# RG-LRU steps advanced in pairs, with four u buffers and neighbouring Sqrts, in a hybrid decoder trunk on eight cores

## The chip, the cores and the metric

The kernel runs on one Trainium2 chip, on 8 NeuronCores. Each core does the same program on its own share: one prompt sequence of 2048 tokens with 16 meta tokens ahead of it, and 16 of the 128 sample sequences with 4 new tokens each. Weights are the same for all cores, and nothing passes between cores. The metric is the device time of the slowest core, in microseconds (us). "PE" is TensorE, "DVE" VectorE, "ACT" ScalarE, "POOL" GpSimd and "SP" SyncE; a line such as L464 is a line of the kernel before.

## What is computed

Four layers follow each other. In each, one projection `w_in` gives q, k, v, the input `xb` of a recurrent branch and its gate; windowed attention and the recurrent branch run on their parts; their normalised results are joined, projected by `w_out`, added to x after a norm, and a SwiGLU layer follows. The recurrent branch is what the change is about:

```python
def rg_lru(xb, conv_prefix, h0, conv_w, conv_b, w_a, b_a, w_i, b_i, lam):
    ...
    for j in range(CONV_W):
        u = u + xc[:, j:j + L] * conv_w[j].astype(xb.dtype)
    ...
    r = jax.nn.sigmoid(...ub @ w_a... + b_a)
    ig = jax.nn.sigmoid(...ub @ w_i... + b_i)
    log_a = LRU_C * r * jax.nn.log_sigmoid(lam.astype(jnp.float32))
    a = jnp.exp(log_a)
    bt = jnp.sqrt(-jnp.expm1(2.0 * log_a)) * ig * u.astype(jnp.float32)
    def step(h, ab):
        a_t, b_t = ab
        h = a_t * h + b_t
        return h, h
    ...
    o_lru = h_seq * jax.nn.gelu(gate, approximate=True)
```

## The kernel before, in words

The program goes over the tokens in two passes: s=0 (64 sample tokens, 16 meta tokens and 1024 prompt tokens, in column tiles of 80, 512 and 512) and s=1 (1024 prompt tokens, two tiles of 512). In each pass it goes through the four layers. All instructions are issued in one program order to in-order engine queues; a small scheduler class puts a semaphore wait wherever an instruction reads or overwrites what another engine wrote or still reads. It keeps one record per named buffer, so a buffer that is written again makes the writer wait for its last readers.

The stage of a layer that matters here (called the LRU stage below) lies between the gate projections and the attention. Four things run in it side by side. PE does six pairs of projections, each for all tiles of the pass: q in four pairs and k in two, each pair giving a plain and a rotated half (the loop over `nqk`; 16 matmuls for one tile of one pair, in two PSUM banks). Four banks serve in rotation, so the third tile of a pair needs the banks of the first one back. They are given back by a multiply on DVE (L607, writes `tmpa`) and a copy on ACT (L609, writes `tmpb`); POOL finishes the rotary embedding from these (L610, L612), with two `tmpa`/`tmpb` buffers in turn. After the six pairs comes the projection of v.

Before each pair, the kernel advances the recurrence by some steps. A step is one channel chunk (four of them) of one tile: 12 steps in s=0, of which the first four are 80 columns wide, and 8 steps in s=1. Step k has four parts, each a function:

- `lru_pre(k)`: the convolution into `u32`: one ACT pass (L461) and three DVE passes (L464).
- `lru_cast(k)`: `u32` to bf16 in `u16`, on ACT (L469).
- `lru_A(k)`: two small PE matmuls (L477, banks 4 and 5), two Tanh (L479 into `lt1`, L481 into `lt2`) and an Exp (L483 into `lt3`) on ACT, a DVE pass (L485), and Sqrt on ACT (L487 into `lt1`).
- `lru_B(k)`: a DVE product (L495), a POOL product (L497), the scan on DVE (L513, over `lt3`, `lt1`, into `lt2`), a one-column copy on POOL (L516) and the product with the gate on POOL (L521).

There are two sets of `lt1`, `lt2`, `lt3`, taken by the parity of k, and three `u32` and `u16` buffers taken by k modulo 3, all in one arena that the attention uses afterwards. So `lru_A(k + 2)` overwrites what `lru_B(k)` reads. One advance in the kernel before issues, for step k: pre(k+2), A(k+1), B(k), cast(k+2). The count of steps is spread over the six pairs: 2 each in s=0, and 1, 1, 2, 1, 1, 2 in s=1. Ahead of the first pair stand pre(0), cast(0), pre(1), cast(1), A(0).

ACT needs another function table for Sqrt than for Tanh and Exp; the compiler puts an ACT_TABLE_LOAD where the table changes, and the profile lists it under the line that it serves.

Of the kernel before, what the change touches and what calls it, by code (L numbers as in the profile page):

```python
# [7 lines left out]
BF16 = mybir.dt.bfloat16  # L8
# [152 lines left out]
def build_program():  # L161
# [34 lines left out]
    with contextlib.ExitStack() as st:  # L196
        S = Sched(nc, st)
# [5 lines left out]
        act = sb("act", [128, 8, TMAX], BF16)  # L203
# [44 lines left out]
        lt = [[av(1536 * i + 512 * j, 512) for j in range(3)] for i in range(2)]  # L248
        u32 = [av(3072 + 512 * i, 512) for i in range(3)]
        u16 = [av(4608 + 256 * i, 256, BF16) for i in range(3)]  # L250
        fsc = sb("fsc", [128, 2])
# [15 lines left out]
        def pk(i):  # L267
# [10 lines left out]
             reads=["prm"], writes=["prm"])  # L278
# [133 lines left out]
        def main_passes():  # L412
          for s in range(2):
# [12 lines left out]
              for l in range(DEPTH):  # L426
# [17 lines left out]
                  def lru_pre(k, lo_, hi_, c):  # L444
                      n = hi_ - lo_
                      uu, ub = u32[k % 3], u16[k % 3]
                      uk, ubk = ("u32", k % 3), ("u16", k % 3)
                      cw = lambda j: prm[:, l, 40 + 4 * c + j:41 + 4 * c + j]
# [18 lines left out]
                  def lru_cast(k, lo_, hi_, c):  # L467
                      n = hi_ - lo_
                      S.op("act", lambda e: e.copy(u16[k % 3][:, 0:n], u32[k % 3][:, 0:n]), reads=[("u32", k % 3)], writes=[("u16", k % 3)])  # L469

                  def lru_A(k, lo_, hi_, c):
                      n = hi_ - lo_
                      lt1, lt2, lt3 = lt[k % 2]
                      k1, k2, k3 = ("lt1", k % 2), ("lt2", k % 2), ("lt3", k % 2)
                      ub, ubk = u16[k % 3], ("u16", k % 3)
                      for wi, bank in ((0, 4), (1, 5)):
                          S.op("pe", lambda e, wi=wi, bank=bank: e.matmul(P[bank][:, 0:n], lhsT=lw[:, wi, c, :], rhs=ub[:, 0:n], start=True, stop=True),  # L477
                               reads=[("wl", 0), ubk], writes=[pk(bank)])
                      S.op("act", lambda e: e.activation(lt1[:, 0:n], P[4][:, 0:n], AF.Tanh, scale=0.5, bias=c8[:, l, 16 + c:17 + c]),  # L479
                           reads=[pk(4), "c8"], writes=[k1])  # L480
                      S.op("act", lambda e: e.activation(lt2[:, 0:n], P[5][:, 0:n], AF.Tanh, scale=0.5, bias=c8[:, l, 20 + c:21 + c]),  # L481
                           reads=[pk(5), "c8"], writes=[k2])
                      S.op("act", lambda e: e.activation(lt3[:, 0:n], lt1[:, 0:n], AF.Exp, scale=c8[:, l, 8 + c:9 + c], bias=c8[:, l, 8 + c:9 + c]),  # L483
                           reads=[k1, "c8"], writes=[k3])
                      S.op("dve", lambda e: e.scalar_tensor_tensor(lt1[:, 0:n], lt3[:, 0:n], 1.0, lt3[:, 0:n], ALU.min, ALU.mult),  # L485
                           reads=[k3, k1], writes=[k1])
                      S.op("act", lambda e: e.activation(lt1[:, 0:n], lt1[:, 0:n], AF.Sqrt, scale=-0.25, bias=q25[:]),  # L487
                           reads=[k1, "q25"], writes=[k1])

                  def lru_B(k, lo_, hi_, c):  # L490
                      n = hi_ - lo_
                      lt1, lt2, lt3 = lt[k % 2]
                      k1, k2, k3 = ("lt1", k % 2), ("lt2", k % 2), ("lt3", k % 2)
                      uu, uk = u32[k % 3], ("u32", k % 3)
                      S.op("dve", lambda e: e.scalar_tensor_tensor(lt2[:, 0:n], lt2[:, 0:n], 1.0, uu[:, 0:n], ALU.add, ALU.mult),  # L495
# [591 lines left out]
```

How the kernel before makes its waits and increments, by code:

```python
    def _need(self, eng, deps):  # L51
        e = self.engs[eng]
        kn = self.known[eng]
        for tl, v in deps.items():
            if v <= 0 or kn.get(tl, 0) >= v:
                continue
            if tl == eng:
                if eng == "pe" or eng == "sp" or v > self.cnt[eng]:
                    continue
            else:
                assert v <= self.cnt[tl], ("wait on un-issued event", eng, tl, v, self.cnt[tl])
            e.wait_ge(self.sem[tl], v)
            kn[tl] = v
# [36 lines left out]
    def op(self, eng, fn, reads=(), writes=(), inc=True):  # L100
        self._need(eng, self._collect(reads, writes, eng))
        ins = fn(self.engs[eng])
        ticket = self.cnt[eng] + 1
        if inc:
            ins.then_inc(self.sem[eng], 1)
            self.cnt[eng] = ticket
        self._record((eng, ticket), reads, writes)
        return ins
# [1 line left out]
    def dma(self, q, out, in_, reads=(), writes=()):  # L110
        pre = "w" if q == "pool" else "d"
        ch = "%s%d" % (pre, self.dma_rr[pre])
        self.dma_rr[pre] = (self.dma_rr[pre] + 1) % self.n_dma
        deps = self._collect(reads, writes)
        if self.cnt[ch] > 0:
            deps[ch] = max(deps.get(ch, 0), self.cnt[ch])
        self._need(q, deps)
        ins = self.engs[q].dma_start(out=out, in_=in_)
        self.cnt[ch] += 16
        ins.then_inc(self.sem[ch], 16)
        self._record((ch, self.cnt[ch]), reads, writes)
        return ins
```

## Time and profile before

| what | us |
|---|---|
| profiled execution, its own time | 4828.49 |
| its span, on the slowest core (core 2) | 4827.4 |
| spans of the eight cores | 4789.7 to 4827.4 |
| two timed runs | 4868.97 and 5106.87 |
| median of these two | 4987.92 |

The page of the profile gives the busy time of each engine over the span, groups of like instructions by source line with the idle time just before them and what ended it, and, for any stretch, the instructions in order of time. A row of the timeline has the start, the duration, the engine, the line and operation, the names it writes and reads, how many instructions were merged into the row, and in square brackets the idle time before it and what released it. All rows below are of core 2.

### The profile page before, as it was taken

What the parts mean: (1) busy time and instruction counts of PE and PEld (TensorE: products, weight loads), DVE (VectorE), ACT (ScalarE), POOL (GpSimd) and SP (SyncE); (2) the same over time, 40 slices, a digit from 0 to 9 for tenths busy, and PEclk for the clock granted to TensorE, in tenths of its full rate; (3) what the DMA queues carried; (4) which work ended last, traced back from release to release, by engine and by line L of the source; (5) the groups of instructions that cost most, each with busy time, mean ns of one, the idle gap of its engine ahead of it and who ended that gap; (6) DMA issues with size and microseconds to landing.
All of it is one profiled execution on the core that took longest, in us unless ns stands there. A gap on an engine that the chain in (4) does not pass through costs nothing.

```text
span 4827.4 us, 61247 instructions; the slowest of 8 cores (4789.7 to 4827.4 us)
## 1 busy us (share of the span) xinstructions
PE 3668.9 (76%) x18520; PEld 1593.2 (33%) x18520; DVE 1850.9 (38%) x3170; ACT 1875.1 (39%) x3420; POOL 1313.7 (27%) x1687
## 2 busy tenths in 40 slices
PE   4568985579964799756896668976798668976797
PEld 2223432234422244322342223432243223422243
DVE  2544145441344421453413453136413543146413
ACT  4543236442254521454321553136412553145411
POOL 1503124221134121350312323125212413125212
PEclk8768987579976699875898778987799878987799
DMA  5223421314323054211343213522153214512153
GB/s 103 29 31 58 69 47 23 44 31 69 47 44 34 18 79 66 34 29 15 51 71 91 59 24 58 79 39 37 22 77 46 48 20 67 78 31 37 27 77 77
DMA packets 178573, 239.80 MB, mean 50 GB/s; under 512 B 76880, under 2 KB 79440, under 8 KB 178000
## 3 DMA queue, kind: packets, MB, share of 16 engines
q0 software_dynamic: 129312, 205.77, 28.4%
q1 hardware_dynamic: 48944, 30.12, 2.4%
q8 instruction: 160, 2.62, 0.2%
q14 instruction: 157, 1.29, 0.1%
HBM read 431.16 MB, written 18.51 MB: 93 GB/s over the span
## 4 chain that ended last, share of the span: by engine, by line
PE 58%; ACT 11%; DVE 10%; issue 8%; POOL 6%; DMA 4%; SPq 1%; ACTq 0%; DVEq 0%; POOLq 0%
PE P L345 50%; POOL x L382 3%; DVE tmpa L380 3%; PE P L693 3%; DVE arena L464 2%; PE P L361 2%; ACT sq L359 2%; DMA arena<-cache_v 1%; ACT arena L701 1%; DMA x<-xT_in 1%; POOL arena L497 1%; ACT arena L702 1%; DVE arena L485 1%; PE P L655 1%; ACT arena L661 1%
## 5 line engine op out<-in xcount | busy, mean ns | idle before, releaser
L345 PE MATMUL P<-act,wsl 128*128 128x512 bf16 (+1 forms) x11520 | 2218.3, 357 | 105.0 <-ACT tmpb L609 31.6
L345 PEld LDWEIGHTS P<-act,wsl 128*128 128x128 bf16 x11520 | 1028.4, 103 | 1284.6 <-issue 276.5
L906 DVE TENSOR_TENSOR H<-P,tmpb 128x512 bf16<-128x512 f32 (+1 forms) x440 | 262.3, 601 | 1307.5 <-PE P L345 1138.6
L382 POOL TENSOR_TENSOR x<-x,tmpa 128x512 f32<-128x512 f32 (+1 forms) x320 | 390.9, 1240 | 1262.2 <-DVE tmpa L380 1075.7
L345 PE MATMUL P<-H,wsl 128*128 128x512 bf16 (+1 forms) x3520 | 647.3, 347 | 16.2 <-DMA wsl<-w_down_u 16.2
L904 ACT ACTIVATE tmpb<-P 128x512 f32<-128x512 f32 (+1 forms) x440 | 231.2, 526 | 1008.7 <-PE P L345 1008.6
L361 PE MATMUL P<-sq,ones 128*128 128x512 bf16 (+1 forms) x720 | 290.3, 445 | 368.2 <-ACT sq L359 350.1
L345 PEld LDWEIGHTS P<-H,wsl 128*128 128x128 bf16 x3520 | 303.5, 99 | 352.9 <-issue 27.6
L380 DVE SCALAR_TENSOR_TENSOR tmpa<-F,prm_sb,rstd 128x512 f32<-128x512 f32 (+1 forms) x320 | 287.9, 933 | 257.0 <-POOL x L382 127.4
L359 ACT ACTIVATE sq<-F 128x512 bf16<-128x512 f32 (+1 forms) x400 | 193.3, 548 | 343.2 <-PE P L361 204.6
L464 DVE SCALAR_TENSOR_TENSOR arena<-F,prm_sb,arena 128x512 f32<-128x512 f32 (+1 forms) x240 | 246.5, 1027 | 202.7 <-ACT arena L461 185.1
L477 PE MATMUL P<-arena,wl 128*128 128x512 bf16 (+1 forms) x160 | 56.6, 436 | 331.5 <-ACT arena L469 305.8
L118 POOL DMA_DIRECT2D wsl<-w_gate_u x176 | 94.4, 536 | 722.1 <-PE P L345 722.1
L361 PEld LDWEIGHTS P<-sq,ones 128*128 128x128 bf16 x720 | 69.7, 100 | 584.4 <-issue 569.0
L372 DVE SCALAR_TENSOR_TENSOR act<-x,prm_sb,rstd 128x512 bf16<-128x512 f32 (+1 forms) x320 | 217.6, 750 | 75.3 <-DMA rope_sb<-rope 37.7
L359 ACT ACTIVATE sq<-x 128x512 bf16<-128x512 f32 (+1 forms) x320 | 156.3, 547 | 165.6 <-DMA x<-xT_in 71.4
L707 DVE TENSOR_TENSOR arena<-P,arena 64x256 f32<-64x256 f32 (+1 forms) x272 | 111.0, 408 | 189.3 <-ACT arena L702 154.9
L497 POOL TENSOR_TENSOR arena<-arena 128x512 f32<-128x512 f32 (+1 forms) x80 | 86.5, 1082 | 331.3 <-DVE arena L495 201.4
L916 ACT COPY F<-P 128x80 f32<-128x80 f32 (+1 forms) x160 | 79.5, 515 | 249.8 <-PE P L345 249.8
L118 POOL DMA_DIRECT2D wsl<-w_down_u x128 | 67.7, 529 | 392.7 <-PE P L345 392.7
L118 POOL DMA_DIRECT2D wsl<-w_up_u x176 | 94.4, 536 | 281.2 <-PE P L345 271.1
L918 DVE TENSOR_TENSOR F<-P,F 128x512 f32<-128x512 f32 (+1 forms) x160 | 93.0, 597 | 173.9 <-PE P L345 166.5
(134 smaller groups left out, 3281.1 us busy)
## 6 DMA issues: line engine op xcount, KB each, us to landing
wsl<-w_gate_u POOLq DMA_DIRECT2D x176, 256.0 KB, 3.9
wsl<-w_up_u POOLq DMA_DIRECT2D x176, 256.0 KB, 4.7
wsl<-w_down_u POOLq DMA_DIRECT2D x128, 352.0 KB, 5.5
wsl<-w_in_u POOLq DMA_DIRECT2D x168, 256.0 KB, 4.8
wsl<-w_out_u POOLq DMA_DIRECT2D x64, 256.0 KB, 4.7
x<-xT_in SPq DMA_DIRECT2D x32, 256.0 KB, 13.1
yT<-x SPq DMA_DIRECT2D x16, 512.0 KB, 2.7
sk_old<-cache_k SPq DMA_DIRECT2D x4, 992.0 KB, 7.2
```

The costliest lines, as they stand in the source:

```text
L118: ins = self.engs[q].dma_start(out=out, in_=in_)
L345: S.op("pe", lambda e, lt=lt, rh=rh, j=j: e.matmul(out_ap, lhsT=lt, rhs=rh, start=(j == 0), stop=(j == n - 1)), reads=rk, writes=[out_key] ...
L359: S.op("act", lambda e, c=c, sqt=sqt: e.activation(sqt[:, 0:n], src[:, ch0 + c, lo_:hi_], AF.Square), reads=akeys(src_name, [ch0 + c], s, ...
L361: S.op("pe", lambda e, c=c, sqt=sqt: e.matmul(P[bank][:, 0:n], lhsT=ones[:], rhs=sqt[:, 0:n], start=(c == 0), stop=(c == nch - 1)), reads= ...
L372: S.op("dve", lambda e: e.scalar_tensor_tensor(act[:, c, lo_:hi_], x[:, c, lo_:hi_], prm[:, l, gcol + c:gcol + c + 1], rs, ALU.mult, ALU.m ...
L380: S.op("dve", lambda e: e.scalar_tensor_tensor(tmpa[j][:, 0:n], F1[:, c, lo_:hi_], prm[:, l, gcol + c:gcol + c + 1], rs, ALU.mult, ALU.mul ...
L382: S.op("pool", lambda e: e.tensor_tensor(x[:, c, lo_:hi_], x[:, c, lo_:hi_], tmpa[j][:, 0:n], ALU.add), reads=akeys("x", [c], s, lo_, hi_) ...
L464: S.op("dve", lambda e, j=j: e.scalar_tensor_tensor(uu[:, p0:n], F1[:, XB0 + c, xl - 3 + j:xl - 3 + j + npr], cw(j), uu[:, p0:n], ALU.mult ...
L497: S.op("pool", lambda e: e.tensor_tensor(lt1[:, 0:n], lt1[:, 0:n], lt2[:, 0:n], ALU.mult), reads=[k1, k2], writes=[k1])
L693: S.op("pe", lambda e, lt=lt, outp=outp, kb=kb, nk=nk, last=last: e.matmul(outp, lhsT=lt, rhs=pt[0:nk, :, kb, :, 0:nq], start=(kb == 0), s ...
L904: S.op("act", lambda e: e.activation(tmpb[j][:, 0:n], P[bg_][:, 0:n], AF.Silu), reads=[pk(bg_)], writes=[("tmpb", j)])
L906: S.op("dve", lambda e: e.tensor_tensor(H[:, c, lo_:hi_], P[bu_][:, 0:n], tmpb[j][:, 0:n], ALU.mult), reads=[pk(bu_), ("tmpb", j)], writes ...
```

## The change

It does three things. The `u32` and `u16` buffers become four each. Sqrt is taken out of `lru_A` into a function of its own, `lru_A2`. An advance now takes two steps at a time, j and j+1, in the order pre(j+2), pre(j+3); B(j), cast(j+2), A(j+2); B(j+1), cast(j+3), A(j+3); A2(j+2), A2(j+3). The start of the stage is pre(0), pre(1), cast(0), A(0), cast(1), A(1), A2(0), A2(1). The sets of `lt1`, `lt2`, `lt3` stay two. In s=1 an advance of one step becomes one of two, and the next, which finds nothing to do, is left out, so that pairs 1, 3, 4 and 6 carry an advance there.

```diff
-        u32 = [av(3072 + 512 * i, 512) for i in range(3)]
-        u16 = [av(4608 + 256 * i, 256, BF16) for i in range(3)]
+        u32 = [av(3072 + 512 * i, 512) for i in range(4)]
+        u16 = [av(5120 + 256 * i, 256, BF16) for i in range(4)]
...
+                  def lru_A2(k, lo_, hi_, c):
+                      n = hi_ - lo_
+                      lt1 = lt[k % 2][0]
+                      k1 = ("lt1", k % 2)
                       S.op("act", lambda e: e.activation(lt1[:, 0:n], lt1[:, 0:n], AF.Sqrt, scale=-0.25, bias=q25[:]),
                            reads=[k1, "q25"], writes=[k1])
...
-                      for _ in range(nsteps):
-                          k = lstate["k"]
...
-                          if k + 2 < len(lsteps):
-                              lru_pre(k + 2, *lsteps[k + 2])
-                          if k + 1 < len(lsteps):
-                              lru_A(k + 1, *lsteps[k + 1])
-                          lru_B(k, lo_, hi_, c)
-                          if k + 2 < len(lsteps):
-                              lru_cast(k + 2, *lsteps[k + 2])
-                          lstate["k"] = k + 1
+                      ns = len(lsteps)
+                      while nsteps > 0 and lstate["k"] < ns:
+                          j = lstate["k"]
+                          for d in (2, 3):
+                              if j + d < ns:
+                                  lru_pre(j + d, *lsteps[j + d])
+                          for d in (0, 1):
+                              if j + d < ns:
+                                  lru_B(j + d, *lsteps[j + d])
+                              if j + d + 2 < ns:
+                                  lru_cast(j + d + 2, *lsteps[j + d + 2])
+                                  lru_A(j + d + 2, *lsteps[j + d + 2])
+                          for d in (2, 3):
+                              if j + d < ns:
+                                  lru_A2(j + d, *lsteps[j + d])
+                          lstate["k"] = min(j + 2, ns)
+                          nsteps -= 2
...
                   lru_pre(0, *lsteps[0])
+                  lru_pre(1, *lsteps[1])
                   lru_cast(0, *lsteps[0])
-                  lru_pre(1, *lsteps[1])
+                  lru_A(0, *lsteps[0])
                   lru_cast(1, *lsteps[1])
-                  lru_A(0, *lsteps[0])
+                  lru_A(1, *lsteps[1])
+                  lru_A2(0, *lsteps[0])
+                  lru_A2(1, *lsteps[1])
```

On DVE, between the rotary products of two pairs of s=0 whose steps are 512 columns wide, the kernel before has these rows (L464 convolution, L485 the pass ahead of Sqrt, L495 the product of B, L513 the scan, L607 the rotary products):

```order
L464 SCALAR_TENSOR_TENSOR arena<-F,prm_sb,arena 128x512 x3
L485 SCALAR_TENSOR_TENSOR arena<-arena 128x512
L495 SCALAR_TENSOR_TENSOR arena<-arena 128x512
L513 SCALAR_TENSOR_TENSOR arena<-arena,hl 128x512
L464 SCALAR_TENSOR_TENSOR arena<-F,prm_sb,arena 128x512 x3
L485 SCALAR_TENSOR_TENSOR arena<-arena 128x512
L495 SCALAR_TENSOR_TENSOR arena<-arena 128x512
L513 SCALAR_TENSOR_TENSOR arena<-arena,hl 128x512
L607 TENSOR_TENSOR tmpa<-P,rope_sb 128x80
```

And the changed kernel these, at the same place (there L500 is the old L495, L518 the old L513, L619 the old L607):

```order
L464 SCALAR_TENSOR_TENSOR arena<-F,prm_sb,arena 128x512 x6
L500 SCALAR_TENSOR_TENSOR arena<-arena 128x512
L518 SCALAR_TENSOR_TENSOR arena<-arena,hl 128x512
L485 SCALAR_TENSOR_TENSOR arena<-arena 128x512
L500 SCALAR_TENSOR_TENSOR arena<-arena 128x512
L518 SCALAR_TENSOR_TENSOR arena<-arena,hl 128x512
L485 SCALAR_TENSOR_TENSOR arena<-arena 128x512
L619 TENSOR_TENSOR tmpa<-P,rope_sb 128x80
```

The six convolution passes now stand together at the head, and each L485 has moved from ahead of a B product and scan to behind them. On ACT, the same place before (L461 first pass of the convolution, L469 the cast, L479 and L481 Tanh, L483 Exp, L487 Sqrt, L609 the copies that free the banks):

```order
L461 ACTIVATE arena<-F,prm_sb 128x512
L479 ACTIVATE arena<-P,c 128x512
L481 ACTIVATE arena<-P,c 128x512
L483 ACTIVATE arena<-arena,c 128x512
L487 ACTIVATE arena<-arena,q 128x512
L469 CAST arena<-arena 128x512
L461 ACTIVATE arena<-F,prm_sb 128x512
L479 ACTIVATE arena<-P,c 128x512
L481 ACTIVATE arena<-P,c 128x512
L483 ACTIVATE arena<-arena,c 128x512
L487 ACTIVATE arena<-arena,q 128x512
L469 CAST arena<-arena 128x512
```

And in the changed kernel (L492 is the old L487, L621 the old L609):

```order
L461 ACTIVATE arena<-F,prm_sb 128x512 x2
L469 CAST arena<-arena 128x512
L479 ACTIVATE arena<-P,c 128x512
L481 ACTIVATE arena<-P,c 128x512
L483 ACTIVATE arena<-arena,c 128x512
L469 CAST arena<-arena 128x512
L479 ACTIVATE arena<-P,c 128x512
L481 ACTIVATE arena<-P,c 128x512
L483 ACTIVATE arena<-arena,c 128x512
L492 ACTIVATE arena<-arena,q 128x512 x2
L621 COPY tmpb<-P 128x80
```

The first Tanh of a pair of steps has moved behind a cast, and both Sqrts stand next to each other, directly ahead of the copies that free the banks. On PE, the four small matmuls of a pair of steps stand ahead of the projections as before.

## Rows read from the trace of the kernel before

**Rows 1.** The page: the span, and PE busy over it (us, share, instructions).
```profile
span 4827.4 us, 61247 instructions; the slowest of 8 cores (4789.7 to 4827.4 us)
PE 3668.9 (76%) x18520; PEld 1593.2 (33%) x18520; DVE 1850.9 (38%) x3170; ACT 1875.1 (39%) x3420; POOL 1313.7 (27%) x1687
```

**Rows 2.** Groups by line: count, busy us, mean ns, idle us before, and releasers.
```profile
L477 PE MATMUL P<-arena,wl 128*128 128x512 bf16 (+1 forms) x160 | 56.6, 436 | 331.5 <-ACT arena L469 305.8 <-ACT arena L479 25.7
...
L487 ACT ACT_TABLE_LOAD x80 | 102.6, 1283 | 145.0 <-DVE arena L485 145.0
L479 ACT ACT_TABLE_LOAD x72 | 92.4, 1283 | 19.9 <-DVE arena L513 16.2 <-PE P L477 2.5
```

**Rows 3.** Timeline of PE, one round of s=0, layer 1.
```profile
809.55 1.01 PE L477 MATMUL P<-arena,wl 128*128 128x512 bf16 x2 [10.07 <-ACT arena L469]
810.36 5.85 PE L345 MATMUL P<-act,wsl 128*128 128x80 bf16 x32
817.41 3.61 PE L345 MATMUL P<-act,wsl 128*128 128x512 bf16 x16 [1.20 <-ACT tmpb L609]
```

**Rows 4.** Timeline of DVE, the same round.
```profile
801.12 5.08 DVE L464 SCALAR_TENSOR_TENSOR arena<-F,prm_sb,arena 128x512 f32<-128x512 f32 x3 [0.70 <-ACT arena L461]
806.13 0.68 DVE L485 SCALAR_TENSOR_TENSOR arena<-arena 128x512 f32<-128x512 f32 x1
806.73 0.68 DVE L495 SCALAR_TENSOR_TENSOR arena<-arena 128x512 f32<-128x512 f32 x1
808.99 1.28 DVE L513 TENSOR_TENSOR_SCAN arena<-arena,hl 128x512 f32<-128x512 f32 x1 [1.58 <-POOL arena L497]
...
813.85 0.69 DVE L485 SCALAR_TENSOR_TENSOR arena<-arena 128x512 f32<-128x512 f32 x1 [0.19 <-ACT arena L483]
...
816.72 1.28 DVE L513 TENSOR_TENSOR_SCAN arena<-arena,hl 128x512 f32<-128x512 f32 x1 [1.58 <-POOL arena L497]
...
821.66 0.69 DVE L607 TENSOR_TENSOR tmpa<-P,rope_sb 128x512 f32<-128x512 f32 x1 [2.92 <-POOL H L612]
823.06 1.74 DVE L464 SCALAR_TENSOR_TENSOR arena<-F,prm_sb,arena 128x512 f32<-128x512 f32 x1 [0.70 <-ACT arena L461]
```

**Rows 5.** Timeline of ACT, the same round.
```profile
810.41 1.28 ACT L479 ACT_TABLE_LOAD   x1 [0.28 <-DVE arena L513]
...
812.35 0.69 ACT L481 ACTIVATE arena<-P,c 128x512 f32<-128x512 f32 x1
...
814.62 1.28 ACT L487 ACT_TABLE_LOAD   x1 [0.88 <-DVE arena L485]
815.91 0.72 ACT L487 ACTIVATE arena<-arena,q 128x512 f32<-128x512 f32 x1
816.54 0.60 ACT L469 CAST arena<-arena 128x512 bf16<-128x512 f32 x1
817.05 0.70 ACT L609 COPY tmpb<-P 128x80 f32<-128x80 f32 x2
```

**Rows 6.** Timeline of POOL, the same round.
```profile
804.19 1.47 POOL L612 TENSOR_TENSOR H<-tmpb,tmpa 128x512 bf16<-128x512 f32 x1 [0.20 <-POOL tmpb L610]
...
818.28 1.27 POOL L521 TENSOR_TENSOR F<-arena,F 128x512 f32<-128x512 f32 x1
```

**Rows 7.** Timeline, where other rounds of the same stage begin and end.
```profile
780.15 4.08 DVE L464 SCALAR_TENSOR_TENSOR arena<-F,prm_sb,arena 128x512 f32<-128x512 f32 x3
...
843.87 0.69 DVE L607 TENSOR_TENSOR tmpa<-P,rope_sb 128x512 f32<-128x512 f32 x1 [3.20 <-POOL kv L617]
...
857.85 3.31 PE L345 MATMUL P<-act,wsl 128*128 128x512 bf16 x8 [3.83 <-DVE tmpa L607]
```

**Rows 8.** Timeline of the LRU stage of s=1, layer 1: its beginning and its end.
```profile
3246.53 2.46 DVE L464 SCALAR_TENSOR_TENSOR arena<-F,prm_sb,arena 128x512 f32<-128x512 f32 x3 [28.19 <-ACT arena L461]
...
3255.37 8.24 PE L345 MATMUL P<-act,wsl 128*128 128x512 bf16 x32
...
3342.09 5.36 PE L345 MATMUL P<-wsl,act 128*128 128x128 bf16 x56 [9.28 <-DVE tmpa L607]
```

More of the change, by code:

```diff
@@ L258, in build_program @@
                     + [("pTc", h, g) for h in range(2) for g in range(4)] + [("pTn", h) for h in range(2)] + ["esr"])
-        LRU_KEYS = ([(nm, i) for nm in ("lt1", "lt2", "lt3") for i in range(2)] + [(nm, i) for nm in ("u32", "u16") for i in range(3)])
+        LRU_KEYS = ([(nm, i) for nm in ("lt1", "lt2", "lt3") for i in range(2)] + [(nm, i) for nm in ("u32", "u16") for i in range(4)])
         def fence(wait_keys, set_keys):
@@ L445, in lru_pre @@
                       n = hi_ - lo_
-                      uu, ub = u32[k % 3], u16[k % 3]
-                      uk, ubk = ("u32", k % 3), ("u16", k % 3)
+                      uu, ub = u32[k % 4], u16[k % 4]
+                      uk, ubk = ("u32", k % 4), ("u16", k % 4)
                       cw = lambda j: prm[:, l, 40 + 4 * c + j:41 + 4 * c + j]
@@ L468, in lru_cast @@
                       n = hi_ - lo_
-                      S.op("act", lambda e: e.copy(u16[k % 3][:, 0:n], u32[k % 3][:, 0:n]), reads=[("u32", k % 3)], writes=[("u16", k % 3)])
+                      S.op("act", lambda e: e.copy(u16[k % 4][:, 0:n], u32[k % 4][:, 0:n]), reads=[("u32", k % 4)], writes=[("u16", k % 4)])
                   def lru_A(k, lo_, hi_, c):
@@ L474, in lru_A @@
                       k1, k2, k3 = ("lt1", k % 2), ("lt2", k % 2), ("lt3", k % 2)
-                      ub, ubk = u16[k % 3], ("u16", k % 3)
+                      ub, ubk = u16[k % 4], ("u16", k % 4)
                       for wi, bank in ((0, 4), (1, 5)):
@@ L493, in lru_B @@
                       k1, k2, k3 = ("lt1", k % 2), ("lt2", k % 2), ("lt3", k % 2)
-                      uu, uk = u32[k % 3], ("u32", k % 3)
+                      uu, uk = u32[k % 4], ("u32", k % 4)
                       S.op("dve", lambda e: e.scalar_tensor_tensor(lt2[:, 0:n], lt2[:, 0:n], 1.0, uu[:, 0:n], ALU.add, ALU.mult),
@@ L541, in lru_advance @@
                   def lru_advance(nsteps):
-                      for _ in range(nsteps):
-                          k = lstate["k"]
-                          if k >= len(lsteps):
-                              return
-                          lo_, hi_, c = lsteps[k]
-                          if k + 2 < len(lsteps):
-                              lru_pre(k + 2, *lsteps[k + 2])
-                          if k + 1 < len(lsteps):
-                              lru_A(k + 1, *lsteps[k + 1])
-                          lru_B(k, lo_, hi_, c)
-                          if k + 2 < len(lsteps):
-                              lru_cast(k + 2, *lsteps[k + 2])
-                          lstate["k"] = k + 1
+                      ns = len(lsteps)
[15 more added lines that the diff above has]
+                          nsteps -= 2
                   def inproj_fm(uidx):
```

## The prediction, made blind

> **What bounds the kernel now.** I read the page first: PE is busy for 76% of 4827.4 us [rows 1], so a change that leaves PE's work alone can only act where PE waits. The groups by line show such a place: the small matmuls of `lru_A` (L477) have 331.5 us of idle PE ahead of them, 305.8 of it ended by the cast on ACT [rows 2]. Then I read one round of s=0 in order of time, engine by engine. By a round I mean the work from the first convolution pass on DVE (L464) after the rotary products of one pair to the same point one pair later; here 801.12 to 823.06, so 21.94 us [rows 4]. In it PE waits 10.07 us for the cast, does the projections, waits 1.20 us for the copy on ACT that frees its banks, and ends with 3.61 us for the third tile [rows 3]. PE is therefore not the bound of a round: a chain over DVE, POOL and ACT is. On DVE stand two convolutions, two scans that wait for POOL's product, and the rotary products that wait for POOL again [rows 4]. What the change is worth is read from this chain.
>
> **What it removes.** Of the 80 table loads for Sqrt and 72 for the first Tanh after it [rows 2], pairing leaves 6 and 5 in a layer of s=0 and 4 and 3 in one of s=1, 72 in all over the four layers; so 80 loads of 1.283 us go, 103 us of ACT time. Most of it is not on the chain. In the round above, two of the four loads stand where ACT would otherwise wait for DVE, and ACT is busy for well under the round.
>
> **What it moves, and the wait that comes with it.** There are still two sets of `lt1` to `lt3`. In the old order A(k+1) needed nothing of B(k), which works on the other set; its Tanhs and Exp ran beside the convolution of k+2. In the new order both A(j+2) and A(j+3) overwrite the sets of B(j) and B(j+1), and these B now stand in the same advance, behind six convolution passes. So the first Tanh of j+2 waits for the scan of j. That this wait is real in this kernel the old round shows where it has the same pair: the table load ahead of a Tanh begins 0.28 us after ACT is idle, released by the scan [rows 5]. Behind the waiting Tanh on ACT stand the cast of j+3, the Tanhs and Exp of j+3, both Sqrts and all copies that free banks; PE's matmuls for j+3 wait for that cast, and every projection of the next pair stands behind them.
>
> **A full round, step by step** (512 columns, s=0; zero is the start of the first L464):
> - Six convolution passes. Beside POOL's rotary work three took 5.08, so 1.69 each [rows 4]; with POOL idle three took 2.46, so 0.82 each [rows 8]. POOL was busy until 805.66 [rows 6], 4.5 us into the old round; in the new one it starts its rotary work earlier against the rotary products, and I take 2.8. That is 1.7 passes at the slow rate and 4.3 at 0.82: 6.4 us. The ends are 4.9 (POOL idle) and 7.2 (POOL busy for 4.5).
> - From the product of B(j) to its scan: 806.73 to 808.99, 2.26 [rows 4].
> - From the scan's start to the table load on ACT: 808.99 to 810.41, 1.42; from there over two Tanhs and Exp to L485 on DVE: 813.85, 3.44 [rows 4, 5].
> - L485, then the product of B(j+1): 0.60 (806.13 to 806.73); again 2.26 to the scan of j+1 [rows 4].
> - The second Tanh of j+3 overwrites `lt2`, which POOL's gate product still reads: that ends at 819.55 where the scan began at 816.72, 2.83 [rows 4, 6].
> - Second Tanh and Exp: 1.4 (812.35 to the start of L485 at 813.85, less 0.1), and 0.1 to start [rows 4, 5].
> - One table load and two Sqrts: 814.62 to 816.54 is a load and one Sqrt, 1.92; the second adds 0.63 (815.91 to 816.54): 2.55 [rows 5].
> - The copy that frees the bank, to PE: 817.05 to 817.41, 0.36 [rows 3, 5].
> - The third tile on PE, 3.61, and the rotary product on DVE, 0.69 and 0.1 of waiting: 4.4 [rows 3, 4]. Then the next convolution begins.
>
> The sum is 28.0 us for 21.94. The first two tiles don't add to it: PE gets to them at about 15.2 (Exp of j+2 ends at 13.4, a cast of 0.60, 0.2 of waiting, matmuls of 1.01 [rows 3, 5]), needs 5.85 [rows 3] and is done at 21.0, 2.6 us before the copy frees the banks. If that cover went, a microsecond of PE would cost a microsecond.
>
> **A layer of s=0.** Three rounds are of this kind. Before they took 20.97 (780.15 to 801.12), 21.94 and 21.50 (823.06 to the end of L607 at 844.56) [rows 4, 7]; at 28.0 they add 7.0, 6.1 and 6.5. Two rounds ahead of them have steps of 80 columns on one or both sides; the same waits stand there with shorter instructions but whole table loads. Between nothing and the 6.1 of a full round I take 4.3 each, since the loads and rotary work stay whole. The last round has no A any more: from 844.56 to PE's third tile at 857.85 it took 13.3 [rows 7]; now it is POOL's rest (2.8), POOL's product (1.3), the scan and gate product (2.9 with the start), a second product and scan (2.7), and the rotary product (0.5): 10.2, so 3.1 less. A layer adds 7.0 + 6.1 + 6.5 + 8.6 - 3.1 = 25.1, four add 100.
>
> **A layer of s=1** (zero is 3246.53 [rows 8]). Before, A(0) and A(1) are all that stands before the first pair, which starts at 8.8. Now A(0) to A(3) do: convolution 2.5, cast 0.6, matmul 0.6, two Tanhs 1.3, load 1.3 and Exp 0.9 end step 0 at 7.2 by the durations above; cast, matmul, Tanhs and Exp of step 1 at 10.5; load and Sqrts 2.55, the ACT pass of the convolution 0.9, six DVE passes 4.9, then 2.26 + 1.42 + 3.4 to the end of Exp of step 2, cast and matmuls 1.7: 27.6. The copy of its first tile comes at 36.0 by the steps above. Here PE can go one pair ahead in the two pairs without an advance, 7.2 us (two tiles of 3.61): 43.2. The two full rounds that follow reach their first free bank after 24.9 and 24.4 (28.0 less the last 4.4, with POOL a little busier under the convolutions, and 0.85 for the rotary product ahead of them), with 1.6 between: 94.1. Then another free pair, 7.2, and the last two B: rotary product 0.9, POOL's backlog 3.6, then as in s=0 1.3 + 2.9 + 2.7 + 0.8, 12.2 in all: 113.5. Before, the projection of v went on at 3342.09, which is 95.6 [rows 8]. A layer adds 18, four add 72.
>
> **Sum.** 4828.5 (the profiled execution's own time) + 100 + 72 = 5001 us, a ratio of 1.036. The two timed runs lie above the profiled one, at 4869.0 and 5106.9, with a median of 4987.9; the sum stands beside the profiled execution, and the ratio is what I forecast. Later stages shift as a whole, since each begins with what this one ends with.
>
> **Rivals.**
> - *The table loads are the chain* (not slower). If the Tanhs did not wait for the scan and each of the 80 loads stood on the path, 103 us would go: 4726. For it: ACT's own row has a load released by DVE ahead of each Sqrt, 145.0 us of idle time before 80 of them [rows 2]. Against it: the scan releases the Tanh [rows 5], and the six passes stand ahead of it. It decides if B(j)'s scan ends before the cast of j+2, which six passes at even 0.82 rule out. The Trainium skill, "ScalarE: Activation LUTs", sections "What ACT_TABLE_LOAD costs" and "Table sets: the hidden batching unit", asks for just such grouping and gives a switch 1.283 us for the load and 1.38 for a drain; by it an estimate is 213 us less, 4616. The trace agrees on the load, but Sqrt begins 1.29 us after its load does [rows 5], and no drain shows.
> - *The chain is longer but partly covered* (within 2%). If POOL is idle under all convolution passes (1.5 less) and the gate product doesn't hold the second Tanh (1.6 less), 3.1 go from each of some 24 rounds, 74 us: 4927. For it: DVE is far from full. Against it: POOL's rotary rows follow the bank copies in every round.
> - *PE's clock falls in the longer waits* (slower still). The small matmuls after 10.07 us of idle take 0.5 each, those of the third tile 3.61/16 = 0.23 [rows 3]. If the third tiles, and the free pairs of s=1, ran at the first rate, 16 x 0.27 x 5 rounds and 32 x 0.27 x 2 pairs add 39 us for a layer in both passes, 156 for four: 5157. Against it: the third tile runs at the fast rate now after a wait of 10 us.
> - *Pairing saves no loads* because something comes between the Sqrts: nothing does on ACT, so I give it nothing of its own; it would add 1.3 to a round, 30 us in all.
>
> **How the numbers follow.** Forecast 0.75, the loads 0.05, partly covered 0.12, the clock 0.08. Unknown terms move the forecast by 1.5 less to 0.8 more in each of 24 rounds (36 less, 19 more) and 34 less to 14 more in the short rounds: 4930 to 5035. The second rival ends at the low edge; above I go towards the third and to the spread of the timed runs: 4925 to 5110. A measurement of this kernel can tell about 2% from no change. Faster has 0.03, the better part of the first rival; same has 0.14, the rest of it and the second; slower has 0.83, the forecast and the third.
>
> **What would show it.** In the new profile: 40 loads for Sqrt and 32 for Tanh; the load ahead of the first Tanh released by the scan (old L513); idle PE before L477 up from 331.5 to about 500; rounds of about 28 us in s=0; the first pair of s=1 near 28 us after the first convolution pass. It is wrong if the rounds stay at 22, or if PE's small matmuls wait for 10 us or less.

## The result and the profile after

The changed kernel is slower: over the runs that can be compared its time is 1.0322 of the one before [1.0283, 1.0361]. Its profiled execution took 4999.96 us against 4828.49 before, 171.5 more. The median of two that stands ahead of the prediction, 4987.92, holds disturbed executions, in which some cores had a lower granted clock; undisturbed ones of the kernel before take mostly 4820 to 4830 us, and of the changed kernel 4994 to 5001. The rows of each kernel below are of the slowest core of its profile, for the changed kernel core 0. Line numbers are those of the kernel that a row is taken from; in the changed kernel L492 is the Sqrt (before L487), L500 and L502 the products of B on DVE and POOL (L495, L497), L518 the scan (L513), L526 the gate product (L521), L619 and L621 the rotary product and the copy that frees a bank (L607, L609).

The page, to be held against [rows 1]:

```profile
span 4998.9 us, 60820 instructions; the slowest of 8 cores (4966.8 to 4998.9 us)
...
PE 3648.3 (73%) x18201; PEld 1591.4 (32%) x18520; DVE 1758.1 (35%) x3170; ACT 1775.2 (36%) x3340; POOL 1289.9 (26%) x1687
```

ACT is busy for 100 us less, DVE for 93 us less, PE for no more than before, and the program is longer. All of it is waiting. The groups by line (count, busy us, mean ns, idle us just before them and what ended it) say where, against [rows 2]:

```profile
L464 DVE SCALAR_TENSOR_TENSOR arena<-F,prm_sb,arena 128x512 f32<-128x512 f32 (+1 forms) x240 | 188.7, 797 | 188.9 <-ACT arena L461 172.0
...
L477 PE MATMUL P<-arena,wl 128*128 128x512 bf16 (+1 forms) x156 | 67.5, 531 | 499.7 <-ACT arena L469 473.6 <-DVE arena L485 26.0
...
L492 ACT ACT_TABLE_LOAD x40 | 51.3, 1283 | 0.7
...
L479 ACT ACT_TABLE_LOAD x32 | 41.1, 1283 | 158.0 <-DVE arena L518 151.5 <-POOL hl L521 6.5
```

PE's idle time ahead of the small matmuls went from 331.5 to 499.7, 168 us, about what the program lost. (That the two agree so closely is partly chance: a kernel further down has 499.0 there and is some 45 us faster than this one.) The loads fell from 80 and 72 to 40 and 32. The wait ahead of a load changed sides: before, 145.0 us stood ahead of the Sqrt loads and 19.9 ahead of the Tanh loads; now 0.7 and 158.0, of which the scan ends 151.5. The convolution passes (L464) lost 58 us of busy time; the row of the kernel before is

```profile
L464 DVE SCALAR_TENSOR_TENSOR arena<-F,prm_sb,arena 128x512 f32<-128x512 f32 (+1 forms) x240 | 246.5, 1027 | 202.7 <-ACT arena L461 185.1 <-DVE arena L464 0.5
```

One full round of s=0, layer 1, in order of time on DVE (start, duration, line, names, count, idle before and its releaser), with the beginnings of the stages of s=0 and s=1 around it; it answers to [rows 4]:

```profile
759.64 0.91 DVE L464 SCALAR_TENSOR_TENSOR arena<-F,prm_sb,arena 128x16 f32<-128x16 f32 x3 [9.50 <-ACT arena L461]
...
811.46 5.82 DVE L464 SCALAR_TENSOR_TENSOR arena<-F,prm_sb,arena 128x512 f32<-128x512 f32 x6
817.20 0.68 DVE L500 SCALAR_TENSOR_TENSOR arena<-arena 128x512 f32<-128x512 f32 x1
819.46 1.28 DVE L518 TENSOR_TENSOR_SCAN arena<-arena,hl 128x512 f32<-128x512 f32 x1 [1.58 <-POOL arena L502]
824.25 0.69 DVE L485 SCALAR_TENSOR_TENSOR arena<-arena 128x512 f32<-128x512 f32 x1 [3.50 <-ACT arena L483]
...
827.13 1.28 DVE L518 TENSOR_TENSOR_SCAN arena<-arena,hl 128x512 f32<-128x512 f32 x1 [1.58 <-POOL arena L502]
831.54 0.69 DVE L485 SCALAR_TENSOR_TENSOR arena<-arena 128x512 f32<-128x512 f32 x1 [3.13 <-ACT arena L483]
...
838.20 0.69 DVE L619 TENSOR_TENSOR tmpa<-P,rope_sb 128x512 f32<-128x512 f32 x1 [5.22 <-PE P L345]
838.80 2.59 DVE L464 SCALAR_TENSOR_TENSOR arena<-F,prm_sb,arena 128x512 f32<-128x512 f32 x2
...
3357.30 4.84 DVE L464 SCALAR_TENSOR_TENSOR arena<-F,prm_sb,arena 128x512 f32<-128x512 f32 x6 [27.88 <-ACT arena L461]
...
3427.68 7.47 DVE L464 SCALAR_TENSOR_TENSOR arena<-F,prm_sb,arena 128x512 f32<-128x512 f32 x6 [1.22 <-ACT arena L461]
```

The same round on ACT, against [rows 5]:

```profile
820.88 1.28 ACT L479 ACT_TABLE_LOAD   x1 [5.27 <-DVE arena L518]
...
828.56 0.69 ACT L479 ACTIVATE arena<-P,c 128x512 f32<-128x512 f32 x1 [3.91 <-DVE arena L518]
830.05 0.69 ACT L481 ACTIVATE arena<-P,c 128x512 f32<-128x512 f32 x1 [0.80 <-POOL F L526]
...
831.46 1.28 ACT L492 ACT_TABLE_LOAD   x1
832.75 1.33 ACT L492 ACTIVATE arena<-arena,q 128x512 f32<-128x512 f32 x2
833.99 0.69 ACT L621 COPY tmpb<-P 128x80 f32<-128x80 f32 x2
```

And on PE, against [rows 3], with the end of this stage (904.68, against 857.85 in [rows 7]) and the stage of s=1, layer 1 (against [rows 8]):

```profile
815.76 1.01 PE L477 MATMUL P<-arena,wl 128*128 128x512 bf16 x2 [5.15 <-ACT arena L469]
824.79 1.01 PE L477 MATMUL P<-arena,wl 128*128 128x512 bf16 x2 [8.02 <-ACT arena L469]
825.60 5.88 PE L345 MATMUL P<-act,wsl 128*128 128x80 bf16 x31
834.34 3.61 PE L345 MATMUL P<-act,wsl 128*128 128x512 bf16 x16 [2.86 <-ACT tmpb L621]
...
904.68 3.30 PE L345 MATMUL P<-act,wsl 128*128 128x512 bf16 x8 [4.39 <-DVE tmpa L619]
...
3384.55 16.21 PE L345 MATMUL P<-act,wsl 128*128 128x512 bf16 x63
...
3452.78 13.97 PE L345 MATMUL P<-act,wsl 128*128 128x512 bf16 x63 [0.33 <-ACT tmpb L621]
...
3473.54 5.31 PE L345 MATMUL P<-wsl,act 128*128 128x128 bf16 x56 [6.35 <-DVE tmpa L619]
```

Read the three together. The scan of B(j) starts at 819.46, the load ahead of the first Tanh of j+2 at 820.88, after 5.27 us in which ACT could do nothing; PE gets the cast of j+3 at 824.79 after 8.02 us. The second Tanh of j+3 at 830.05 waits for POOL's gate product. The two Sqrts need one load, then the copy frees the banks and the third tile runs from 834.34. The round is 27.34 us (811.46 to 838.80). The loss lies in this stage: from the first convolution pass to the attention's first cast (L814 before, L826 after), the eight stages take 944.5 us before and 1114.5 after, 170.0 more, and everything else takes 1.5 more.

### The profile page after: what moved, and what is told of

Same layout as the page of the kernel before. It is cut to its first block, busy times and chain, and to the rows that moved or that the text cites. A ratio compares the mean times of both kernels' runs of the same rounds, so it can differ in the third digit from the quotient of the medians.

```text
span 4998.9 us, 60820 instructions; the slowest of 8 cores (4966.8 to 4998.9 us)
## 1 busy us (share of the span) xinstructions
PE 3648.3 (73%) x18201; PEld 1591.4 (32%) x18520; DVE 1758.1 (35%) x3170; ACT 1775.2 (36%) x3340; POOL 1289.9 (26%) x1687
## 4 chain that ended last, share of the span: by engine, by line
PE 58%; DVE 11%; ACT 11%; issue 9%; POOL 6%; DMA 4%; DVEq 0%; ACTq 0%; SPq 0%; POOLq 0%
PE P L345 50%; POOL x L382 3%; DVE arena L464 3%; PE P L705 3%; DVE tmpa L380 3%; PE P L361 2%; ACT sq L359 2%; POOL arena L502 1%; DMA arena<-cache_v 1%; DVE arena L518 1%; ACT arena L713 1%; DVE act L372 1%; DMA x<-xT_in 1%; ACT arena L483 1%; PE P L667 1%
## 5 line engine op out<-in xcount | busy, mean ns | idle before, releaser
L477 PE MATMUL P<-arena,wl 128*128 128x512 bf16 (+1 forms) x156 | 67.5, 531 | 499.7 <-ACT arena L469 473.6
L464 DVE SCALAR_TENSOR_TENSOR arena<-F,prm_sb,arena 128x512 f32<-128x512 f32 (+1 forms) x240 | 188.7, 797 | 188.9 <-ACT arena L461 172.0
L359 ACT ACTIVATE sq<-x 128x512 bf16<-128x512 f32 (+1 forms) x320 | 156.5, 547 | 168.0 <-DMA x<-xT_in 73.0
L502 POOL TENSOR_TENSOR arena<-arena 128x512 f32<-128x512 f32 (+1 forms) x80 | 86.5, 1081 | 420.9 <-DVE arena L500 282.4
L477 PEld LDWEIGHTS P<-arena,wl 128*128 128x128 bf16 x160 | 10.9, 103 | 546.0 <-issue 546.0
L928 ACT COPY F<-P 128x80 f32<-128x80 f32 (+1 forms) x160 | 79.5, 515 | 249.8 <-PE P L345 242.7
```

The source lines that it names most:

```text
L359: S.op("act", lambda e, c=c, sqt=sqt: e.activation(sqt[:, 0:n], src[:, ch0 + c, lo_:hi_], AF.Square), reads=akeys(src_name, [ch0 + c], s, ...
L464: S.op("dve", lambda e, j=j: e.scalar_tensor_tensor(uu[:, p0:n], F1[:, XB0 + c, xl - 3 + j:xl - 3 + j + npr], cw(j), uu[:, p0:n], ALU.mult ...
L502: S.op("pool", lambda e: e.tensor_tensor(lt1[:, 0:n], lt1[:, 0:n], lt2[:, 0:n], ALU.mult), reads=[k1, k2], writes=[k1])
```

## The experiments

The theory: the two sets of `lt` buffers, not the loads, set the time of the pairs. The rivals: the grouped Sqrt or the four u buffers cost something themselves; or the six passes ahead of B cost it, with any number of sets. First each part alone.

**Three sets in the changed kernel.** One part of the arena and two new buffers make a third set, and A, A2 and B take the set by k modulo 3:

```diff
+        lt += [[av(6144, 512)] + [sb("ltx%d" % j, [128, 512])[:, :] for j in range(2)]]
...
-                      lt1, lt2, lt3 = lt[k % 2]
+                      lt1, lt2, lt3 = lt[k % 3]
```

> The changed kernel with three sets of lt1 to lt3 (k modulo 3) instead of two, nothing else. Theory (A waits for B only because it overwrites the set that B reads): the first Tanh of a pair starts right after its small matmul, Exp of j+2 ends about 8.2 us after the first convolution pass instead of 12.7, and the second A is held by the scan of j+1 no more; a full round of s=0 falls from 27.3 to about 20.2, the first pair of s=1 starts near 23 instead of 27 us; about 200 us less than the changed kernel, near 4800, a ratio to before of 0.99. Rival (six convolution passes ahead of both B on DVE and the two A behind each other cost as much whatever the sets): the round stays above 26 and the time above 4950.

Measured: 4833 to 4839 us, a ratio of 1.0028 [1.0015, 1.0041] to the kernel before. So the two sets cost 140 to 170 of the 171.5 us: 155 to 168 by the times, and 142 by the two ratios. (The 1.0322 is a little low: it comes out only if the 4868.97 of the table is counted among the times of before, which otherwise lie at 4826 to 4839.) The groups by line and the round on ACT (its lines are one higher):

```profile
L478 PE MATMUL P<-arena,wl 128*128 128x512 bf16 (+1 forms) x160 | 69.0, 532 | 364.6 <-ACT arena L470 364.6
...
L480 ACT ACT_TABLE_LOAD x32 | 41.1, 1283 | 24.5 <-PE P L478 24.5
```

```profile
803.75 1.28 ACT L480 ACT_TABLE_LOAD   x1 [0.81 <-PE P L478]
```

The first Tanh now waits for its own matmuls and not for a scan. The round on DVE:

```profile
797.93 6.67 DVE L465 SCALAR_TENSOR_TENSOR arena<-F,prm_sb,arena 128x512 f32<-128x512 f32 x6
...
819.23 4.29 DVE L465 SCALAR_TENSOR_TENSOR arena<-F,prm_sb,arena 128x512 f32<-128x512 f32 x3
```

21.30 us, where 20.2 were expected: the six passes took 6.67 beside POOL. The size was missed by some 35 to 40 us: with the wait gone, the pairs are no better than the old order. The longer start of s=1 is part of it: in layer 1 the projection of v comes 98.3 us after the first pass there, 95.6 before, so four such layers are 11 us worse. Where the rest stands was not separated.

**Sqrt back in its place, two sets.** Pairs and four u buffers stay; `lru_A2` is folded into `lru_A` again:

```diff
-                  def lru_A2(k, lo_, hi_, c):
...
-                          for d in (2, 3):
-                              if j + d < ns:
-                                  lru_A2(j + d, *lsteps[j + d])
```

> The changed kernel with each Sqrt back inside its own A, so pairs but no grouping; two sets. Theory (the waits set the chain, the loads are a smaller term): the cast of j+3 and PE's second small matmuls come 2.8 us later, the first Tanh of j+3 pays a load (1.3) and the last Sqrt a wait for DVE instead of a second Sqrt (0.25 more); 1.5 us a full round, some 40 to 60 us over the changed kernel, near 5050. Rival (the loads are the chain): 80 loads of 1.28 come back, 100 us or more, 5100.

One execution gave 5064.74. A second comparison:

> Pairs with each Sqrt inside its own A, two sets, once more beside the kernel before on the same chip. Theory (loads are a smaller term than the waits): 1.045 to 1.052 of before, so 60 to 90 us over the changed kernel's 1.032. Rival (the loads are the chain): 1.055 or more.

It gave 5062.01 and 5071.44 beside 4821.64 to 4825.5 of the kernel before on that chip: 1.049 to 1.051. So the grouping is worth 60 to 90 us where it stands (61 to 77 by the times, 82 to 91 by the ratios), and does not cost. The groups by line:

```profile
L487 ACT ACT_TABLE_LOAD x80 | 102.6, 1283 | 63.3 <-DVE arena L485 63.3
L479 ACT ACT_TABLE_LOAD x72 | 92.4, 1283 | 185.8 <-DVE arena L513 174.0 <-PE P L477 10.5 <-POOL hl L516 1.3
L477 PE MATMUL P<-arena,wl 128*128 128x512 bf16 (+1 forms) x156 | 67.3, 530 | 609.0 <-ACT arena L469 609.0
```

The loads are 80 and 72 again, and 63.3 us of waiting for L485 stand ahead of a Sqrt, which the grouped Sqrts don't have (0.7).

**Three sets, Sqrt in its place.** Both edits together.

> Three sets and each Sqrt inside its own A: pairs without grouping and without the wait for B. Theory: the load and Sqrt of j+2 now stand ahead of the cast of j+3 on the chain, a round is about 24.3 against 20.2 with grouping; 80 to 120 us over the kernel with three sets and grouping, near 4900. So grouping is worth more here than with two sets, where the scan covers part of it. Rival (grouping is worth the same in both): 40 to 60 us between the two.

4947.38 and 4956.30, 1.0268 [1.0238, 1.0298]: some 110 to 120 us over the three sets with grouped Sqrts (116 by the ratios). The grouping is worth more here than with two sets; that the loads are then nearer to the chain is the theory above and was not followed row by row. Against the kernel before, this one is 125 to 134 us slower, though no Tanh in it waits for a scan: issuing steps in pairs costs that by itself, and with three sets the grouping gives about as much back. The idle time ahead of PE's small matmuls here:

```profile
L478 PE MATMUL P<-arena,wl 128*128 128x512 bf16 (+1 forms) x156 | 66.7, 526 | 499.0 <-ACT arena L470 499.0
```

**Four u buffers alone**, and **three sets in the old order**: the kernel before with the first of these edits, and the kernel before with the second (each with the indices that belong to it):

```diff
-        u32 = [av(3072 + 512 * i, 512) for i in range(3)]
-        u16 = [av(4608 + 256 * i, 256, BF16) for i in range(3)]
+        u32 = [av(3072 + 512 * i, 512) for i in range(4)]
+        u16 = [av(5120 + 256 * i, 256, BF16) for i in range(4)]
```

```diff
+        lt += [[av(5376, 512)] + [sb("ltx%d" % j, [128, 512])[:, :] for j in range(2)]]
```

> The kernel before with four u32 and u16 buffers and nothing else. Theory: no wait in the old order ends on a u buffer, so no change: ratio 0.998 to 1.002. Rival (the deeper u buffers are worth something by themselves, or their new place in the arena costs something): outside 0.99 to 1.01.

> The order of the kernel before with three sets of lt1 to lt3 and four u buffers. Theory: in the old order A(k+1) works on the set that B(k) doesn't use, and the Tanh of k+2 waits only 0.3 to 1.2 us for a scan, beside convolution passes on DVE; so a third set is worth little here: 0 to 30 us, ratio 0.994 to 1.000. Rival (a third set is worth about as much in any order): 100 us or more less.

4821.37 and 4822.70 beside 4820 to 4827, and 4818.02 and 4829.27 beside 4822.80: no change in either. The text of the second speaks of four u buffers; the kernel that ran has three, so each part was tested alone and not both together in the old order. L477's row with four u buffers is that of [rows 2] to the digit in its waits:

```profile
L477 PE MATMUL P<-arena,wl 128*128 128x512 bf16 (+1 forms) x160 | 56.2, 433 | 331.5 <-ACT arena L469 305.8 <-ACT arena L479 25.7
```

So neither buffer does anything in the old order. The four u buffers only make the pairs possible; the third set is missed only in the pairs.

**The steps spread over the tiles.** If a round is a chain over DVE, POOL and ACT with PE's tiles behind it, one could issue steps between the tiles instead of two ahead of a pair. In the kernel before, ahead of its change:

```diff
-                      lru_advance((len(lsteps) * nqk) // 6 - lstate["k"])
...
+                          slot += 1
+                          lru_advance((len(lsteps) * slot) // (6 * len(tiles)) - lstate["k"])
```

> The kernel before (two sets, three u buffers, Sqrt in A), with each step advanced by itself behind the rotary product of one tile, spread over all tiles of the six pairs, instead of one or two steps ahead of a pair. Theory (PE's idle time before the small matmuls comes from the second step of an advance, whose cast is only just issued): each small matmul finds its cast done a tile earlier, so the 306 us of PE's wait for the cast fall below 100, DVE needs about 8 us a step and becomes the bound of the stage, and the stage falls from 125 to about 107 in s=0 and from 96 to about 72 in s=1; 170 us less than before, near 4655, ratio 0.965. Rival (the chain through DVE, POOL and ACT is as long wherever the step stands): ratio 0.99 or above, with the wait moved from the small matmuls to the banks.

> The spread order once more, timed in five rounds, since its gain over the kernel before is below one per cent. If the profile's reading holds (PE's wait for the cast is halved, but DVE and POOL collide more and the waits move to the banks): 20 to 30 us below before, ratio 0.994 to 0.997. If the first comparison was chance: an interval that holds 1.000.

4796.76 to 4803.61, and again 4793.18 to 4801.07: 0.9941 [0.9923, 0.9959]. With the next kernel it is the fastest version found, by 28 us and not by the 170 expected. The groups by line of the first, and the row of the projection of v there and, last, in the kernel before:

```profile
L464 DVE SCALAR_TENSOR_TENSOR arena<-F,prm_sb,arena 128x512 f32<-128x512 f32 (+1 forms) x240 | 266.2, 1109 | 193.7 <-ACT arena L461 176.0 <-issue 0.2
...
L477 PE MATMUL P<-arena,wl 128*128 128x512 bf16 (+1 forms) x160 | 55.2, 436 | 242.9 <-ACT arena L469 156.5 <-ACT tmpb L609 86.2
...
L345 PE MATMUL P<-wsl,act 128*128 128x128 bf16 (+2 forms) x576 | 54.6, 273 | 92.2 <-DVE H L631 45.8 <-DVE tmpa L607 29.4 <-ACT tmpb L609 10.0
```

```profile
L345 PE MATMUL P<-wsl,act 128*128 128x128 bf16 (+2 forms) x576 | 44.8, 250 | 39.4 <-DVE tmpa L607 37.1 <-ACT tmpb L609 2.2
```

Read quickly, L477's row says that the wait for the cast halved, 305.8 to 156.5, and that 86.2 of it came back as a wait for L609, the copies that free the banks. But the small matmuls need nothing of L609, and the order of time shows what they wait for:

```profile
784.44 0.60 ACT L469 CAST arena<-arena 128x512 bf16<-128x512 f32 x1
784.95 0.70 ACT L609 COPY tmpb<-P 128x80 f32<-128x80 f32 x2
785.18 0.59 PE L477 MATMUL P<-arena,wl 128*128 128x512 bf16 x2 [3.21 <-ACT tmpb L609]
```

The matmul begins 0.14 us after the cast ends (785.04), and so do, within 0.01, all 64 that waited, whichever of the two the row names: a short copy behind the cast has merely ended in between. All of the 242.7 (156.5 and 86.2; 266.6 in the second profile) is the wait for the cast. It fell by a fifth, from 305.8, and did not move to the banks. What did grow is PE's idle time ahead of the projection of v, from 39.4 to 92.2, and the passes got slower (1109 ns each, 1027 before). From the first pass to the attention the eight stages lost 43 us, 9 in a layer of s=0 and 1.5 in one of s=1, where 18 and 24 were expected; outside the stages the program is 12 us longer, and why was not followed.

**The same with three sets.**

> The spread order with three sets of lt1 to lt3. Theory: one step at a time never has A behind the B of the same set, so as e6, within 1%. Rival: 50 us or more below e6.

4792.84 and 4801.80: the third set gives nothing here either.

**B's products ahead of the passes.** POOL's product of B (L502) makes the scan wait 1.58 us twice in a round. In the next three kernels the two products of B are issued ahead of the convolution and the scan stays behind it, so that POOL works while DVE convolves: in the changed kernel, in that with three sets, and in the spread one. In the spread one the scan of step k thereby also moves ahead of A(k+1), which it followed. The edit in the changed kernel:

```diff
-                  def lru_B(k, lo_, hi_, c):
+                  def lru_B1(k, lo_, hi_, c):
...
+                  def lru_B2(k, lo_, hi_, c):
...
+                          for d in (0, 1):
+                              if j + d < ns:
+                                  lru_B1(j + d, *lsteps[j + d])
...
-                                  lru_B(j + d, *lsteps[j + d])
+                                  lru_B2(j + d, *lsteps[j + d])
```

> The changed kernel (two sets, grouped Sqrt) with both products of B (DVE, then POOL) moved ahead of the convolution passes of the advance; the scans stay where they are. Theory (POOL's product, 2.26 us from the DVE product to the scan, stands twice on the chain of a round): both are covered by the six convolution passes, the first Tanh of j+2 starts about 1 us earlier and the scan of j+1 about 2.3 us earlier after L485; a full round of s=0 falls from 27.3 to about 24.1, and the time by about 100 us, near 4900, ratio 1.015. Rival (only the reuse of the sets counts, the products are covered already): within 30 us of the changed kernel.

> Products of B first, and three sets. Theory: with the wait for B gone, the chain is the six convolution passes, one A, the cast of j+3, PE's small matmuls and two tiles; the products were mostly beside it, so only 0 to 1 us a round is left to gain: 4810 to 4840, ratio 0.997 to 1.003 to before, within 30 us of three sets alone. Rival (the two terms add): another 80 us or more below three sets alone, 4760 or less.

> The spread order (two sets, three u buffers, Sqrt in A, one step behind the rotary product of a tile), with the products of B ahead of the convolution passes and the scan behind them, then A. Theory (in the spread order DVE is the bound of the stage, about 9 us a step, of which 1.6 to 2.5 are its wait for POOL's product): a step falls to about 7 us, 20 steps a layer, 80 to 130 us less than the spread order, 4670 to 4720, ratio 0.97 to 0.98. Rival (convolution passes collide with POOL for as long as the wait was, or the wait moves to L485): within 30 us of the spread order.

In the changed kernel 4942.0 and 4945.1, a ratio of about 1.024, so 50 to 60 us better than it by the times (some 40 by the ratios) and not 100; with three sets 4860.4 to 4865.7, 1.0078 [1.0055, 1.0101], 25 us worse than three sets alone; spread 4825.5 to 4842.5, 1.0014 [1.0000, 1.0027], 35 us worse than spread alone. The round of the first on DVE shows what was given back:

```profile
802.70 2.59 DVE L500 SCALAR_TENSOR_TENSOR arena<-arena 128x512 f32<-128x512 f32 x2
805.21 6.64 DVE L464 SCALAR_TENSOR_TENSOR arena<-F,prm_sb,arena 128x512 f32<-128x512 f32 x6
811.77 1.28 DVE L523 TENSOR_TENSOR_SCAN arena<-arena,hl 128x512 f32<-128x512 f32 x1
...
828.84 2.58 DVE L500 SCALAR_TENSOR_TENSOR arena<-arena 128x512 f32<-128x512 f32 x2
```

The scan waits for nothing, but the two products took 2.59 (two of 0.68 in the changed kernel) and the six passes 6.64 (5.82 there), so the first scan starts 9.07 us into the round and not, as in the changed kernel, 8.00; the round is 26.14 us, where 24.1 were expected. In the spread kernel a pass went from 1109 to 1164 ns:

```profile
L464 DVE SCALAR_TENSOR_TENSOR arena<-F,prm_sb,arena 128x512 f32<-128x512 f32 (+1 forms) x240 | 279.4, 1164 | 284.3 <-ACT arena L461 267.1
```

That is 13 us of busy time. More grew in waiting: DVE's for ACT's first pass of the convolution from 176.0 to 267.1, and ACT's for L485 ahead of the Sqrt loads from 158.7 to 271.7. Since the scan also moved ahead of A here, the 35 us are not shown to come from POOL beside the passes.

## Why the prediction was right, and where it was wrong

**What bounds, and the new wait: right.** "So the first Tanh of j+2 waits for the scan of j" is the row at 820.88, and the kernel with three sets shows that this wait is the loss: without it the time is that of before but for 13 us. (That it comes out so near is a balance of two terms that the forecast didn't tell apart: the pairs alone cost 125 to 134 us, and the grouping gives 110 to 120 back.) L477's idle time was forecast at about 500 and is 499.7; the loads are 40 and 32 as counted.

**The full round: 28.0 forecast, 27.34 measured.** By its steps, from the rows above: six passes 5.74 to the product (forecast 6.4), product to scan 2.26 (2.26), scan to load 1.42 (1.42), load to L485 3.37 (3.44), the second product and scan 2.88 (2.86), the gate product's hold 2.92 (2.83), Tanh and Exp to L485 1.49 (1.5), load and two Sqrts to the copy 2.53 (2.55), the copy 0.35 (0.36), the third tile to the next pass 4.46 (4.4); the load begins 0.08 before L485, so the sum is 27.34. One term was off, the six passes, by 0.66: POOL's rotary work was taken to last 2.8 us into the round. On POOL it ended at 813.50, 2.0 into it:

```profile
812.03 1.47 POOL L624 TENSOR_TENSOR H<-tmpb,tmpa 128x512 bf16<-128x512 f32 x1 [0.20 <-POOL tmpb L622]
```

**A layer of s=0: 25.1 forecast, 23.4 measured** in layer 1. From the first full round to the last third tile 77.70 before (780.15 to 857.85 in [rows 7]) became 93.22 (811.46 to 904.68), 15.5 more where 16.5 were forecast. From the first pass to there it is 51.82 (759.64 to 811.46) against 43.96 in the kernel before, whose first pass is the row below: 7.9 more, 8.6 forecast.

```profile
736.19 0.91 DVE L464 SCALAR_TENSOR_TENSOR arena<-F,prm_sb,arena 128x16 f32<-128x16 f32 x3 [9.50 <-ACT arena L461]
```

**A layer of s=1: 18 forecast, 20.7 measured.** The first pair starts 27.25 after the first pass (3357.30 to 3384.55; forecast 27.6). Its first free bank after the two full rounds comes at 95.5 (3452.78; forecast 94.1): the six passes there took 7.47 beside POOL. The end took 20.8 from there (forecast 19.4), so v goes on at 116.2 and not at 113.5. The errors of the two kinds of layer go opposite ways. Over all four layers, from the first pass to the attention, s=0 lost 89 us where the Sum has 100, and s=1 lost 81 where it has 72. That 170 so nearly meets 172 is luck.

**The step that failed is the Sum, in the term it starts from.** "4828.5 (the profiled execution's own time) + 100 + 72 = 5001" is right for the execution it starts from (4999.96), and so is the ratio beside it, 1.036: the two profiled executions differ by 1.0355. But the time before that the forecast was given is the median of two timed runs, 4987.92, and beside it 5001 is 0.3% more, so no change, while the same text gave slower a chance of 0.83. Time and chances were thus told on two scales. On that of the median the measured ratio makes 4987.92 x 1.0322 = 5148.5, above the range, which ended at 5110. The forecast saw the difference ("the sum stands beside the profiled execution, and the ratio is what I forecast") and still took the time, and most of the range, from the profiled one; on the median's scale the sum would have been 4987.9 x 1.036, some 5167, with the range moved as well. The new wait and the price of the whole change were not what failed; the 100 and the 72 were each off by about a tenth, as said above.

**The rivals.** *The loads are the chain* fell with the sign. The Sqrt kernels show what was true in it: grouping is worth 60 to 90 us with two sets and 110 to 120 with three, not nothing. The forecast priced the saved loads at 1.3 us a round, 30 us in all, for the load only; in the kernel with Sqrt in place ACT also waits 63.3 us for L485 ahead of it. How the rest divides was not followed. By the Trainium skill, "ScalarE: Activation LUTs", section "What ACT_TABLE_LOAD costs", a switch costs a load of 1.283 us and a drain of 1.38. The trace agrees on the load, 1283 ns; the Sqrt begins 1.29 us after the load does (831.46 to 832.75), so no drain shows here either. *Partly covered* fell: the gate product does hold the second Tanh (830.05, `<-POOL F L526`), and six passes took as little as that rival needs (4.9) only at the head of s=1, 4.84, against 5.82 in the full round of s=0 and 7.47 in that of s=1. *The clock* fell: the third tile still takes 3.61. The small matmuls do run at 531 ns each instead of 436, which is 11 us of PE over the program.

## What to carry to other kernels

A software pipeline that issues two steps at a time needs another copy of every buffer that the moved instructions overwrite; deepening one (u, to four) and not the other (`lt`, still two) turns the missing copy into a wait, and in an in-order queue everything behind the waiting instruction pays, here casts, Sqrts and bank copies. Look for the write that now meets an older reader before counting what is saved: 80 table loads went, 103 us, and the program lost 171. Here supplying the missing copy only brought the pairs level with the old order; the one gain, 0.6%, came from issuing single steps between the tiles. When a row puts a wait down to an instruction that the waiting one doesn't need, look at the order of time before believing it. And take a time forecast and the number it will be compared with from the same scale.

## What was not expected of the hardware

Work on POOL is not free cover for DVE. A convolution pass takes 0.82 us with POOL idle [rows 8], 1.69 beside POOL [rows 4], and POOL suffers as well: its two products of B, 1.26 each alone in the changed kernel, took 3.37 together under the passes in that kernel with the products first:

```profile
804.70 3.37 POOL L502 TENSOR_TENSOR arena<-arena 128x512 f32<-128x512 f32 x2
```

The Trainium skill, "SBUF — State Buffer", section "SBUF: two separate sides", says that a VectorE instruction with two SBUF inputs and a GpSimd instruction that reads SBUF take a shared port pair one at a time, for the whole instruction. The rows agree in direction: six passes and two products take 6.64 and 3.37 side by side, 5.82 and 2.52 in the changed kernel. Of the three kernels that moved POOL's product under the passes one gained about half of the 100 us expected, and two lost 25 and 35; how much of that is the port no run separates. The other side of it stands in the changed kernel: there POOL idles under most of the passes, and L464 lost 58 us of busy time without any DVE work being taken away.
